# Experts stage of a diffusion-backbone kernel: transposes of gathered rows and of scaled sums dealt out between blocks of product matmuls instead of issued in two bursts

## The chip, the cores and the metric

The kernel runs on one core of one Trainium2 chip. The metric is the device time of one execution in microseconds (us). The kernel before was timed three times: 3714.07, 3715.53 and 3716.66 us, median 3715.53 us.

## The reference, cut to what matters

The program is one layer of a hybrid diffusion backbone on 2048 latent tokens and 128 context tokens of width 1024: modulation, attention and retention, output projection, then expert-choice routed SwiGLU experts and a final norm. The change touches only the experts:

```python
cap = CAPACITY_FACTOR * T // N_EXPERTS          # 256 latent rows, 16 context rows
aff = softmax(h @ w_router); gates, idx = top_k(aff.T, cap)
xg = h[idx]                                     # gather the rows of an expert
a = xg @ w_gate[e]; u = xg @ w_up[e]            # 1024 x 1024 each
y = (silu(a) * u) @ w_down[e]
y = y * gates
out = zeros.at[idx].add(y)                      # scatter back; 16 experts
```

## The kernel before, in words

`experts` handles 16 experts one after the other. Each engine has its own instruction stream and its own body per expert; body 0 and body 15 are written out, bodies 1 to 14 are a hardware loop (`over_experts`). SLOTS is 272: 256 latent rows and 16 context rows of one expert, held in ROWS = 128, 128 and 16.

**Weights.** An expert's three 1024x1024 matrices arrive in PER = 12 blocks of 256 columns, through a ring of 4 buffers `raw`. Blocks 0 to 7 alternate gate and up, blocks 8 to 11 are down. SP issues the loads. ACT rounds a block to `w_hi` (`split`, L2224) and DVE makes the rest `w_lo` (`split`, L2274), three blocks ahead of TensorE. ACT's split of block n+3 waits until the products of block n-1 are done, since they use the same buffer.

**Products.** For each block TensorE does two column halves, each of 8 chunks times three passes (`three_pass`, L92 to L94), so 48 matmuls of 128x272. The halves of an expert are numbered q = 0 to 23 and take six PSUM banks in turn. ACT takes silu of the gate halves (L2251), DVE multiplies with the up halves (L2295), ACT and DVE make `h_hi` (L2254) and `h_lo` (L2298), which are the input of blocks 8 to 11. Those are evicted by ACT to `yT` (L2263).

**Two bursts.** After block 7 TensorE runs `turn_rows(e + 1)`: 8 steps of three transposes (L2163) from `xg` to two PSUM banks `ps_t` used in turn; ACT modulates each into `xT` (L2232), then makes `x_hi` (L2236), and DVE `x_lo` (L2279). After block 11 TensorE runs the sums: 6 steps of four transposes (L2210) from `yT` to the same two banks; DVE multiplies each with the gates into `yg` (L2309). A step of either kind waits for the eviction of the step that had its bank.

**GpSimd.** POOL gathers rows by indirect DMA (`gather`, three DMAs, L2136) and scatters `yg` with addition (three DMAs, L2147). Its stream is, in this order and unchanged by the change:

```python
gather(0)
for e in range(NE):
    if e + 1 < NE:
        gather(e + 1)                   # waits x_turned >= (e + 1) * DC
    pool.wait_ge(yg_ok, (e + 1) * 6)    # all six sums of expert e
    ...                                 # scatter of expert e, 3 DMAs
```

`x_turned` counts row steps, so gather(e + 1) waits until the rows of expert e have left `xg`, and it stands behind the scatter of expert e - 1 in POOL's stream.

Of the kernel before, what the change touches and what calls it, by code (L numbers as in the profile page):

```python
# [6 lines left out]
P = 128  # L7
D = 1024
DC = D // P
# [20 lines left out]
NE = 16  # L30
FF = 1024
FC = FF // P
# [2025 lines left out]
def experts(nc, g, a, s):  # L2058

    with ExitStack() as ctx:  # L2060
# [31 lines left out]

        NP = 3 * FF // P
        assert NP % BANKS == 0 and PER % RING == 0

        def over_experts(eng, body):
            body(0, False)
            with eng.Fori(1, NE - 1) as e:
                body(e, False)
            body(NE - 1, True)  # L2100
# [49 lines left out]

        @block.tensor
        def _(pe):
            def turn_rows(e):
                pe.wait_ge(xg_in, (e + 1) * 48)
                for c in range(DC):
                    b = c % 2
                    if c >= 2:
                        pe.wait_ge(xT_ok, e * 2 * DC + (c - 1) * 2)
                    elif not (isinstance(e, int) and e == 0):
                        pe.wait_ge(xT_ok, e * 2 * DC)  # L2160
                        pe.wait_ge(yg_ok, (e - 1) * 6)
                    for n, m in enumerate(ROWS):
                        ins = nc.tensor.transpose(ps_t[b][:, n * P:n * P + m], xg[0:m, n, c * P:(c + 1) * P],  # L2163
                                                  g["ident"][0:m, 0:m])
                    ins.then_inc(x_turned, 1)

            def load_products(e, n, x_h, x_l):

                pe.wait_ge(w_hi_ok, e * PER + n + 1)
                pe.wait_ge(w_lo_ok, e * PER + n + 1)  # L2170
                for half_at in range(2):
                    q = 2 * n + half_at
                    free_bank(e, q)
                    for c in range(DC):
                        r = slice(half_at * P, (half_at + 1) * P)
                        ins = three_pass(nc, ps[q % BANKS][:, 0:SLOTS], w_hi[n % RING][:, c, r], w_lo[n % RING][:, c, r],
                                         x_h[:, c, :], x_l[:, c, :], c == 0, c == DC - 1)
                    ins.then_inc(mm_done, 1)

            def free_bank(e, q):  # L2180

                q -= BANKS
                if q < 0:
                    return
                if q < 2 * FC:

                    pe.wait_ge(prod_ok, e * FC + (q // 4) * 2 + q % 2 + 1)
                else:
                    pe.wait_ge(yT_ok, e * 2 * DC + (q - 2 * FC + 1) * 2)

            def body(e, last):
                pe.wait_ge(x_hi_ok, e + 1)
                pe.wait_ge(x_lo_ok, e + 1)
                for n in range(8):
                    load_products(e, n, x_hi, x_lo)
                if not last:
                    turn_rows(e + 1)
                pe.wait_ge(h_hi_ok, (e + 1) * 4)
                pe.wait_ge(h_lo_ok, (e + 1) * 4)
                for n in range(8, PER):  # L2200
                    load_products(e, n, h_hi, h_lo)
                pe.wait_ge(yT_ok, (e + 1) * 2 * DC)
                for q in range(6):
                    n, half_at = q // 2, q % 2
                    m = ROWS[n]
                    if q < 2:
                        pe.wait_ge(xT_ok, (e + 2) * 2 * DC if not last else (e + 1) * 2 * DC)
                    pe.wait_ge(yg_ok, e * 6 + max(q - 1, 0))
                    for c in range(4):
                        ins = nc.tensor.transpose(ps_t[q % 2][0:m, c * P:(c + 1) * P], yT[:, half_at * 4 + c, n * P:n * P + m],  # L2210
                                                  g["ident"][:, :])
                    ins.then_inc(y_turned, 1)

            turn_rows(0)
            over_experts(pe, body)

        @block.scalar
        def _(act):
            def split(e, n):

                act.wait_ge(w_in[n % RING], (e * (PER // RING) + n // RING + 1) * 16)
                if not (isinstance(e, int) and e == 0 and n < RING):
                    act.wait_ge(mm_done, (e * PER + n - RING + 1) * 2)
                nc.scalar.activation(w_hi[n % RING][:, :, :], raw[n % RING][:, :, :], ACT.Copy).then_inc(w_hi_ok, 1)  # L2224

            def rows(e):
                if not (isinstance(e, int) and e == 0):
                    act.wait_ge(x_lo_ok, e)
                for c in range(DC):
                    act.wait_ge(x_turned, e * DC + c + 1)  # L2230
                    for lo, hi, who in ((0, CAP, LAT), (CAP, SLOTS, CTX)):
                        nc.scalar.activation(xT[:, c, lo:hi], ps_t[c % 2][:, lo:hi], ACT.Identity,  # L2232
                                             bias=g["mod"][:, SHIFT2 + c, who:who + 1],
                                             scale=g["gain"][:, 1, c, who:who + 1]).then_inc(xT_ok, 1)
                act.wait_ge(xT_ok, (e + 1) * 2 * DC)
                nc.scalar.activation(x_hi[:, :, :], xT[:, :, :], ACT.Copy).then_inc(x_hi_ok, 1)  # L2236

            for n in range(AHEAD):
                split(0, n)
            rows(0)  # L2240

            def body(e, last):
                for n in range(PER):
                    if not (last and n + AHEAD >= PER):
                        split(e, n + AHEAD)
                    if n < 8 and n % 2 == 0:
                        for half_at in range(2):
                            q = 2 * n + half_at
                            act.wait_ge(mm_done, e * NP + q + 1)
                            act.wait_ge(prod_ok, e * FC + n if isinstance(n, int) else 0)  # L2250
                            nc.scalar.activation(act_g[half_at][:, :], ps[q % BANKS][:, 0:SLOTS], ACT.Silu).then_inc(silu_ok, 1)  # L2251
                    elif n < 8:
                        act.wait_ge(prod_ok, e * FC + n + 1)
                        nc.scalar.activation(h_hi[:, n - 1:n + 1, :], hT[:, :, :], ACT.Copy).then_inc(h_hi_ok, 1)  # L2254
                    else:
                        for half_at in range(2):
                            q = 2 * n + half_at
                            c = q - 2 * FC
                            act.wait_ge(mm_done, e * NP + q + 1)
                            if c == 0:  # L2260
                                act.wait_ge(y_turned, e * 6)
                            for lo, hi, who in ((0, CAP, LAT), (CAP, SLOTS, CTX)):
                                nc.scalar.activation(yT[:, c, lo:hi], ps[q % BANKS][:, lo:hi], ACT.Copy,  # L2263
                                                     scale=g["mod"][:, GATE2 + c, who:who + 1]).then_inc(yT_ok, 1)
                    if n == 7 and not last:
                        rows(e + 1)

            over_experts(act, body)

        @block.vector  # L2270
        def _(dve):
# [10 lines left out]
                split(0, n)  # L2282
            rows(0)

            def body(e, last):
                for n in range(PER):
                    if not (last and n + AHEAD >= PER):
                        split(e, n + AHEAD)
                    if n < 8 and n % 2:
                        dve.wait_ge(h_lo_ok, e * 4 + n // 2)  # L2290
                        for half_at in range(2):
# [5 lines left out]
                        dve.wait_ge(h_hi_ok, e * 4 + n // 2 + 1)  # L2297
                        nc.vector.tensor_tensor(h_lo[:, n - 1:n + 1, :], hT[:, :, :], h_hi[:, n - 1:n + 1, :].bitcast(F32),  # L2298
                                                ALU.subtract).then_inc(h_lo_ok, 1)
                    if n == 7 and not last:  # L2300
                        rows(e + 1)
                dve.wait_ge(y_out, e * 48)
                for q in range(6):
                    n, half_at = q // 2, q % 2
                    m = ROWS[n]
                    dve.wait_ge(y_turned, e * 6 + q + 1)
                    gate = g["gates"][0:m, e, n:n + 1] if isinstance(e, int) else \
                        g["gates"][0:m, bass.ds(e, 1), n:n + 1].rearrange("p a n -> p (a n)")
                    nc.vector.tensor_scalar(yg[0:m, n, half_at * 512:(half_at + 1) * 512], ps_t[q % 2][0:m, :], gate, None, ALU.mult)\  # L2309
                        .then_inc(yg_ok, 1)  # L2310

            over_experts(dve, body)

        blocks.close()
        k.clear()
# [132 lines left out]
```

## Time and profile before

| | |
|---|---|
| median of three runs | 3715.53 us |
| span of the profiled execution | 3714.3 us, mean granted TensorE clock 0.930 |
| TensorE matmul busy | 3218.3 us, 87% |
| DVE busy | 1898.2 us, 51% |
| ACT busy | 1684.9 us, 45% |
| POOL busy | 411.5 us, 11% |

Times within the trace count from the start of the span; this one execution's span is within the range of the three timed runs, and no other time of its own is shown. PE is TensorE's matmul side, PEld its weight loads, DVE the vector engine, ACT the scalar engine, POOL GpSimd, SP the engine that issues weight DMAs. PEclk is the granted TensorE clock as a share of full speed. The experts stage takes from 2251 to 3642 us.

### The profile page before, as it was taken

How to read it: one execution, taken by the hardware profiler on the slowest of the kernel's cores; microseconds unless marked ns; L12 is line 12 of the kernel's file. 1: busy time of each engine (PE TensorE's matmuls, PEld its weight loads, DVE VectorE, ACT ScalarE, POOL GpSimd, SP SyncE). 2: the span in 40 equal slices, each digit the busy share in tenths (PEclk: the TensorE clock that was granted, in tenths of full speed). 3: DMA queues.
4: the chain of work that ended last, by engine and by line, in shares of the span. 5: the costliest groups of instructions: out<-in, count | busy, mean ns of one | idle time of the engine just before them, and what ended most of it. 6: DMA issues, size and time to landing. Idle time of an engine off the chain costs nothing. (4 is left out here: it accounts for less than half of the span.)

```text
span 3714.3 us, 60620 instructions
## 1 busy us (share of the span) xinstructions
PE 3218.3 (87%) x21856; PEld 2937.0 (79%) x21856; DVE 1898.2 (51%) x3485; ACT 1684.9 (45%) x3239; POOL 411.5 (11%) x400
## 2 busy tenths in 40 slices
PE   6999985679999999998699558999999999999991
PEld 6788874568888888888588547998999999999891
DVE  2222217467777877777333474444444444444443
ACT  2222212457676676676333005444444444444542
POOL 0233324300000000000000000111111111111101
PEclk9999998789999999999799558999999999999996
DMA  5112124310000000000344005555555555555535
GB/s 209 58 57 76 57 71 130 110 36 23 24 25 25 25 25 25 25 25 20 117 150 147 23 15 191 172 171 171 160 175 174 183 173 169 170 169 170 166 114 210
DMA packets 307599, 393.69 MB, mean 106 GB/s; under 512 B 13808, under 2 KB 263872, under 8 KB 306496
## 3 DMA queue, kind: packets, MB, share of 16 engines
q1 hardware_dynamic: 293680, 338.64, 27.9%
q0 software_dynamic: 10240, 35.66, 3.8%
q10 hardware_dynamic: 3600, 18.35, 1.2%
q8 instruction: 48, 0.79, 0.1%
q14 instruction: 31, 0.25, 0.0%
HBM read 318.68 MB, written 74.06 MB: 106 GB/s over the span
## 5 line engine op out<-in xcount | busy, mean ns | idle before, releaser
L2274 DVE TENSOR_TENSOR e_w_lo<-e_raw,e_w_hi 128x2048 fp32r<-128x2048 f32 x192 | 439.8, 2290 | 458.3 <-ACT e_w_hi L2224 458.3
L92 PE MATMUL e_ps<-e_x_hi,e_w_hi 128*128 128x272 f32 x2048 | 595.2, 291 | 7.9 <-issue 7.9
L94 PE MATMUL e_ps<-e_x_hi,e_w_lo 128*128 128x272 f32 x2048 | 593.7, 290 | 0.0
L93 PE MATMUL e_ps<-e_x_lo,e_w_hi 128*128 128x272 f32 x2048 | 591.7, 289 | 0.0
L1467 DVE TENSOR_TENSOR a_pT_lo<-a_ps_t,a_pT_hi 128x512 fp32r<-128x512 f32 (+1 forms) x648 | 381.1, 605 | 176.7 <-ACT a_pT_hi L1367 174.5
L1367 ACT ACTIVATE a_pT_hi<-a_ps_t 128x512 fp32r<-128x512 f32 (+1 forms) x648 | 329.3, 529 | 269.2 <-PE a_ps_t L1237 251.6
L2224 ACT ACTIVATE e_w_hi<-e_raw 128x2048 fp32r<-128x2048 f32 x192 | 366.0, 1906 | 164.4 <-DMA e_raw<-in_w_gate 160.0
L1227 PE MATMUL a_ps_s<-a_keys,a_qT 128*128 128x448 f32 (+2 forms) x1296 | 355.6, 388 | 79.3 <-ACT a_prob L1359 78.5
L92 PEld LDWEIGHTS e_ps<-e_x_hi,e_w_hi 128*128 128x128 f32 x2048 | 386.8, 189 | 11.7 <-issue 11.5
L93 PEld LDWEIGHTS e_ps<-e_x_lo,e_w_hi 128*128 128x128 f32 x2048 | 387.1, 189 | 0.0
L94 PEld LDWEIGHTS e_ps<-e_x_hi,e_w_lo 128*128 128x128 f32 x2048 | 386.5, 189 | 0.0
L1442 DVE TENSOR_REDUCE a_mx<-a_ps_s 128x1 f32<-128x896 f32 (+2 forms) x392 | 350.3, 894 | 8.8 <-PE a_ps_s L1227 8.7
L1359 ACT ACTIVATE a_prob<-a_ps_s,a_nm 128x896 f32<-128x896 f32 (+2 forms) x392 | 336.2, 858 | 14.8 <-DVE a_nm L1450 14.6
L1237 PE MATMUL a_ps_t<-ident,a_prob 128*128 128x128 f32 x2184 | 311.0, 275 | 12.4 <-ACT a_attT L1375 4.9
L92 PE MATMUL e_ps<-e_h_hi,e_w_hi 128*128 128x272 f32 x1024 | 311.9, 305 | 2.0 <-ACT e_h_hi L2254 2.0
L1227 PEld LDWEIGHTS a_ps_s<-a_keys,a_qT 128*128 128x128 f32 x1296 | 217.7, 192 | 115.9 <-ACT a_prob L1359 104.9
L94 PE MATMUL e_ps<-e_h_hi,e_w_lo 128*128 128x272 f32 x1024 | 308.4, 301 | 0.0
L93 PE MATMUL e_ps<-e_h_lo,e_w_hi 128*128 128x272 f32 x1024 | 308.1, 301 | 0.0
L1255 PE MATMUL a_ps_o<-a_pT_hi,a_vals 128*128 128x256 f32 x1092 | 300.6, 303 | 2.7 <-ACT a_o_sum L1379 2.0
L1237 PEld LDWEIGHTS a_ps_t<-ident,a_prob 128*128 128x128 f32 x2184 | 252.4, 141 | 36.4 <-DVE a_pT_lo L1467 9.4
L1255 PE MATMUL a_ps_o<-a_pT_lo,a_vals 128*128 128x256 f32 x1092 | 278.6, 283 | 0.0
L92 PE MATMUL p_psP<-w_in_hi,p_hhi 128*128 128x512 f32 (+1 forms) x680 | 254.4, 374 | 4.7 <-DVE p_hlo L414 4.7
(269 smaller groups left out, 5592.1 us busy)
## 6 DMA issues: line engine op xcount, KB each, us to landing
e_raw<-in_w_gate SPq DMA_DIRECT2D x64, 1024.0 KB, 5.2
e_raw<-in_w_up SPq DMA_DIRECT2D x64, 1024.0 KB, 5.2
e_raw<-in_w_down SPq DMA_DIRECT2D x64, 1024.0 KB, 5.6
a_wm<-in_w_mod SPq DMA_DIRECT2D x32, 512.0 KB, 4.0
s_ret<-p_pr SPq DMA_DIRECT2D x17, 768.0 KB, 3.6
m_raw<-in_w_in ACTq DMA_DIRECT2D x8, 1152.0 KB, 7.0
o_cT<-s_ct SPq DMA_DIRECT2D x17, 512.0 KB, 4.8
s_x<-o_x SPq DMA_DIRECT2D x17, 512.0 KB, 5.0
```

What stands on the lines that cost most here:

```text
L92: nc.tensor.matmul(out, w_hi, x_hi, start=first, stop=False)
L93: nc.tensor.matmul(out, w_hi, x_lo, start=False, stop=False)
L94: return nc.tensor.matmul(out, w_lo, x_hi, start=False, stop=last)
L1227: ins = nc.tensor.matmul(ps_s[:, b, 0:w], qT[:, h, :], keys[:, part, h // QPK, src:src + w], start=(part == 0), stop=(part == 1))
L1237: ins = nc.tensor.transpose(ps_t[b][:, c % 4, :], prob[h % 2][:, c * P:(c + 1) * P], g["ident"][:, :])
L1255: ins = nc.tensor.matmul(ps_o[:, :, :], vals[:, src, grp * GROUP // QPK, :, :].rearrange("p d f -> p (d f)"), part[grp % 2][:, c, :, :], s ...
L1359: nc.scalar.activation(seg_probs(i, h, seg), seg_scores(seg, seg_width(i, seg)), ACT.Exp, bias=nm[:, h % 2:h % 2 + 1], scale=scale, accum_ ...
L1367: nc.scalar.activation(out, ps_t[b][:, 0:out.shape[1], :], ACT.Copy).then_inc(hi_kept, 1)
L1442: nc.vector.tensor_reduce(mx[:, h % 2, seg:seg + 1], seg_scores(seg, seg_width(i, seg)), AXY, ALU.max)\
L1467: nc.vector.tensor_tensor(pT_lo[h // 2 % 2][:, out, h % 2, :], ps_t[b][:, 0:m, :], pT_hi[h // 2 % 2][:, out, h % 2, :].bitcast(F32), ALU.s ...
L2224: nc.scalar.activation(w_hi[n % RING][:, :, :], raw[n % RING][:, :, :], ACT.Copy).then_inc(w_hi_ok, 1)
L2274: nc.vector.tensor_tensor(w_lo[n % RING][:, :, :], raw[n % RING][:, :, :], w_hi[n % RING][:, :, :].bitcast(F32), ALU.subtract).then_inc(w_ ...
```

## The change

TensorE's, ACT's and DVE's streams of the experts are rewritten; SP's and POOL's are not. The rows of the next expert are transposed two steps at a time after blocks 3, 4, 5 and 7. The sums of an expert are transposed two steps at a time after blocks 0, 1 and 2 of the next expert's body (after the loop for the last one). ACT's and DVE's parts follow at the head of the next block's turn, behind the split. The one wait for all of h before block 8 becomes a wait for three quarters of it before chunk 0 and for the rest before chunk 6 of that block. The wait for banks 0 to 5 of a new expert, which the old wait on `yT` before the sums covered, is now explicit.

```diff
+        SUMS_AFTER = {0: (0, 1), 1: (2, 3), 2: (4, 5)}
+        ROWS_AFTER = {3: (0, 1), 4: (2, 3), 5: (4, 5), 7: (6, 7)}
 # TensorE
-            def turn_rows(e):
-                pe.wait_ge(xg_in, (e + 1) * 48)
-                for c in range(DC):
+            def turn_rows(e, c):
+                b = c % 2
+                if c == 0:
+                    pe.wait_ge(xg_in, (e + 1) * 48)
...
+            def turn_sums(e, q):
+                n, half_at = q // 2, q % 2
+                m = ROWS[n]
+                if q == 0:
+                    pe.wait_ge(yT_ok, (e + 1) * 2 * DC)
+                    pe.wait_ge(xT_ok, (min(e + 2, NE) if isinstance(e, int) else e + 2) * 2 * DC)
+                if q >= 2:
+                    pe.wait_ge(yg_ok, e * 6 + q - 1)
+                for c in range(4):
+                    ins = nc.tensor.transpose(...)
+                ins.then_inc(y_turned, 1)
...
+                        if q == 2 * FC and c in (0, DC - 2):
+                            pe.wait_ge(h_hi_ok, e * 4 + 3 + c // (DC - 2))
+                            pe.wait_ge(h_lo_ok, e * 4 + 3 + c // (DC - 2))
...
-                for n in range(8):
-                    load_products(e, n, x_hi, x_lo)
-                if not last:
-                    turn_rows(e + 1)
-                pe.wait_ge(h_hi_ok, (e + 1) * 4)
-                pe.wait_ge(h_lo_ok, (e + 1) * 4)
-                for n in range(8, PER):
-                    load_products(e, n, h_hi, h_lo)
-                pe.wait_ge(yT_ok, (e + 1) * 2 * DC)
-                for q in range(6):
...
+                for n in range(PER):
+                    load_products(e, n, *((x_hi, x_lo) if n < 8 else (h_hi, h_lo)))
+                    if not (isinstance(e, int) and e == 0):
+                        for q in SUMS_AFTER.get(n, ()):
+                            turn_sums(e - 1, q)
+                    if not last:
+                        for c in ROWS_AFTER.get(n, ()):
+                            turn_rows(e + 1, c)
 # ACT, in the loop over blocks n, behind split(e, n + AHEAD)
+                    if not last:
+                        for c in ROWS_AFTER.get(n - 1, ()):
+                            rows(e + 1, c)
+                        if n == 8:
+                            rows_hi(e + 1)
 # DVE, in the loop over blocks n, behind split(e, n + AHEAD)
+                    if not (isinstance(e, int) and e == 0):
+                        for q in SUMS_AFTER.get(n - 1, ()):
+                            sums(e - 1, q)
```

## Rows read from the trace of the kernel before

**Rows 1.** Windows of bodies 0, 1-14, 15: length, PE busy, PEclk, DMA share, GB/s.

```profile
2251.48:2340.47 88.99, 85.89 (x625) 0.94 0.43 145
2340.47:3559.44 1218.97, 1166.52 (x8738) 0.97 0.55 170
3559.44:3641.50 82.06, 78.22 (x602) 0.98 0.28 78
```

**Rows 2.** Waits of PE, 13 middle bodies: total us, times, longest.

```profile
PE e_ps_t L2163 <- ACT e_xT L2232: 19.6, 39, 1.1
PE e_ps_t L2210 <- ACT e_yT L2263: 12.0, 13, 1.0
PE e_ps_t L2210 <- DVE e_yg L2309: 10.8, 26, 0.5
```

**Rows 3.** Timeline, PE, one body: start, duration, instruction, [idle before <-releaser].

```profile
2601.80 0.36 PE L92 MATMUL e_ps<-e_x_hi,e_w_hi 128*128 128x272 f32 x1 [0.17 <-issue]
...
2650.31 1.07 PE L2163 MATMUL e_ps_t<-ident,e_xg 128*128 128x128 f32 x6
2652.49 1.31 PE L2163 MATMUL e_ps_t<-ident,e_xg 128*128 128x128 f32 x6 [1.11 <-ACT e_xT L2232]
...
2657.18 0.59 PE L92 MATMUL e_ps<-e_h_hi,e_w_hi 128*128 128x272 f32 x1
2657.57 0.43 PE L93 MATMUL e_ps<-e_h_lo,e_w_hi 128*128 128x272 f32 x1
2657.80 0.43 PE L94 MATMUL e_ps<-e_h_hi,e_w_lo 128*128 128x272 f32 x1
```

**Rows 4.** Windows, behind the row burst: length, five engines' busy, PEclk, DMA, GB/s.

```profile
2657.20:2662.00 4.80, 4.80 (x22) 4.80 (x22) 1.81 (x1) 4.71 (x5) 0.00 (x0) 0.50 0.00 0
```

**Rows 5.** Timeline, PEld and PE, sums burst ending that body.

```profile
2684.71 0.86 PEld L2210 LDWEIGHTS e_ps_t<-ident,e_yT 128*128 128x128 f32 x8 [1.11 <-issue]
2684.74 1.07 PE L2210 MATMUL e_ps_t<-ident,e_yT 128*128 128x128 f32 x8 [0.92 <-ACT e_yT L2263]
...
2689.38 0.36 PE L92 MATMUL e_ps<-e_x_hi,e_w_hi 128*128 128x272 f32 x1 [0.17 <-issue]
```

**Rows 6.** Timeline, ACT and DVE, behind blocks 2 and 3 of that body.

```profile
2620.24 0.40 ACT L2251 ACTIVATE e_act<-e_ps 128x272 f32<-128x272 f32 x1 [2.63 <-PE e_ps L94]
...
2622.47 2.29 DVE L2274 TENSOR_TENSOR e_w_lo<-e_raw,e_w_hi 128x2048 fp32r<-128x2048 f32 x1 [2.93 <-ACT e_w_hi L2224]
...
2626.38 0.44 DVE L2295 TENSOR_TENSOR e_hT<-e_act,e_ps 128x272 f32<-128x272 f32 x1 [1.27 <-PE e_ps L94]
...
2629.35 2.29 DVE L2274 TENSOR_TENSOR e_w_lo<-e_raw,e_w_hi 128x2048 fp32r<-128x2048 f32 x1 [1.08 <-ACT e_w_hi L2224]
```

**Rows 7.** Timeline, DVE and POOL, start of that body, and the final scatter.

```profile
2601.13 1.40 DVE L2309 TENSOR_SCALAR e_yg<-e_ps_t,gates 16x512 f32<-16x512 f32 x2 [0.15 <-PE e_ps_t L2210]
2602.45 2.27 DVE L2274 TENSOR_TENSOR e_w_lo<-e_raw,e_w_hi 128x2048 fp32r<-128x2048 f32 x1
2602.80 3.41 POOL L2147 DMA_INDIRECT s_x<-e_yg,token  x1 [74.61 <-DVE e_yg L2309]
...
2610.02 1.03 POOL L2136 DMA_INDIRECT e_xg<-s_xn,token  x1 [0.30 <-issue]
...
2613.79 0.85 POOL L2136 DMA_INDIRECT e_xg<-s_xn,token  x1 [0.30 <-issue]
...
3642.19 1.57 POOL L2147 DMA_INDIRECT s_x<-e_yg,token  x1 [74.54 <-DVE e_yg L2309]
```

**Rows 8.** Tile view of e_xg, issues of 2246-2250, then of 2600-2640.

```profile
DMA to landing us min/median/max: 4.3/5.0/5.1
...
DMA to landing us min/median/max: 6.5/7.6/8.1
```

**Rows 9.** Timeline, PE, body 15, between blocks 7 and 8.

```profile
3607.81 0.29 PE L94 MATMUL e_ps<-e_x_hi,e_w_lo 128*128 128x272 f32 x1
3610.12 0.36 PE L92 MATMUL e_ps<-e_h_hi,e_w_hi 128*128 128x272 f32 x1 [2.02 <-ACT e_h_hi L2254]
```

More of the change, by code:

```diff
@@ L2152, in _ @@
         def _(pe):
-            def turn_rows(e):
-                pe.wait_ge(xg_in, (e + 1) * 48)
-                for c in range(DC):
[L2156 to L2165, printed above, removed]
+            def turn_rows(e, c):
+                b = c % 2
+                if c == 0:
+                    pe.wait_ge(xg_in, (e + 1) * 48)
+                if c >= 2:
+                    pe.wait_ge(xT_ok, e * 2 * DC + (c - 1) * 2)
+                elif not (isinstance(e, int) and e <= 1):
+                    pe.wait_ge(yg_ok, (e - 1) * 6)
+                elif e == 1:
+                    pe.wait_ge(xT_ok, 2 * DC)
+                for n, m in enumerate(ROWS):
+                    ins = nc.tensor.transpose(ps_t[b][:, n * P:n * P + m], xg[0:m, n, c * P:(c + 1) * P],
+                                              g["ident"][0:m, 0:m])
+                ins.then_inc(x_turned, 1)
+            def turn_sums(e, q):
[7 more added lines that the diff above has]
+                for c in range(4):
+                    ins = nc.tensor.transpose(ps_t[q % 2][0:m, c * P:(c + 1) * P], yT[:, half_at * 4 + c, n * P:n * P + m],
+                                              g["ident"][:, :])
+                ins.then_inc(y_turned, 1)
             def load_products(e, n, x_h, x_l):
@@ L2180, in free_bank @@
             def free_bank(e, q):
+                if q < BANKS:
+                    if not (isinstance(e, int) and e == 0):
+                        pe.wait_ge(yT_ok, (e - 1) * 2 * DC + (q + 2 * DC // 2 - BANKS + 1) * 2)
+                    return
                 q -= BANKS
-                if q < 0:
-                    return
                 if q < 2 * FC:
@@ L2193, in body @@
                 pe.wait_ge(x_lo_ok, e + 1)
-                for n in range(8):
-                    load_products(e, n, x_hi, x_lo)
-                if not last:
-                    turn_rows(e + 1)
-                pe.wait_ge(h_hi_ok, (e + 1) * 4)
-                pe.wait_ge(h_lo_ok, (e + 1) * 4)
-                for n in range(8, PER):
-                    load_products(e, n, h_hi, h_lo)
-                pe.wait_ge(yT_ok, (e + 1) * 2 * DC)
-                for q in range(6):
[L2204 to L2214, printed above, removed]
+                for n in range(PER):
[6 more added lines that the diff above has]
+                            turn_rows(e + 1, c)
+            for c in range(DC):
+                turn_rows(0, c)
             over_experts(pe, body)
+            for q in range(6):
+                turn_sums(NE - 1, q)
         @block.scalar
@@ L2224, in split, with rows, rows_hi @@
                 nc.scalar.activation(w_hi[n % RING][:, :, :], raw[n % RING][:, :, :], ACT.Copy).then_inc(w_hi_ok, 1)
-            def rows(e):
-                if not (isinstance(e, int) and e == 0):
[L2228 to L2235, printed above, removed]
+            def rows(e, c):
+                if c == 0 and not (isinstance(e, int) and e == 0):
+                    act.wait_ge(x_lo_ok, e)
+                act.wait_ge(x_turned, e * DC + c + 1)
+                for lo, hi, who in ((0, CAP, LAT), (CAP, SLOTS, CTX)):
+                    nc.scalar.activation(xT[:, c, lo:hi], ps_t[c % 2][:, lo:hi], ACT.Identity,
+                                         bias=g["mod"][:, SHIFT2 + c, who:who + 1],
+                                         scale=g["gain"][:, 1, c, who:who + 1]).then_inc(xT_ok, 1)
+            def rows_hi(e):
+                act.wait_ge(xT_ok, (e + 1) * 2 * DC)
+                if not (isinstance(e, int) and e == 0):
+                    act.wait_ge(mm_done, (e - 1) * NP + 2 * FC)
                 nc.scalar.activation(x_hi[:, :, :], xT[:, :, :], ACT.Copy).then_inc(x_hi_ok, 1)
@@ L2239, in _ @@
                 split(0, n)
-            rows(0)
+            for c in range(DC):
+                rows(0, c)
+            rows_hi(0)
             def body(e, last):
@@ L2264, in body @@
                                                      scale=g["mod"][:, GATE2 + c, who:who + 1]).then_inc(yT_ok, 1)
-                    if n == 7 and not last:
-                        rows(e + 1)
             over_experts(act, body)
@@ L2283, in _, with sums @@
             rows(0)
+            def sums(e, q):
+                n, half_at = q // 2, q % 2
+                m = ROWS[n]
+                if q == 0 and not (isinstance(e, int) and e == 0):
+                    dve.wait_ge(y_out, e * 48)
+                dve.wait_ge(y_turned, e * 6 + q + 1)
+                gate = g["gates"][0:m, e, n:n + 1] if isinstance(e, int) else \
+                    g["gates"][0:m, bass.ds(e, 1), n:n + 1].rearrange("p a n -> p (a n)")
+                nc.vector.tensor_scalar(yg[0:m, n, half_at * 512:(half_at + 1) * 512], ps_t[q % 2][0:m, :], gate, None, ALU.mult)\
+                    .then_inc(yg_ok, 1)
             def body(e, last):
@@ L2288, in body @@
                         split(e, n + AHEAD)
+                    if not (isinstance(e, int) and e == 0):
+                        for q in SUMS_AFTER.get(n - 1, ()):
+                            sums(e - 1, q)
                     if n < 8 and n % 2:
@@ L2299, in body @@
                                                 ALU.subtract).then_inc(h_lo_ok, 1)
-                    if n == 7 and not last:
+                    if n == 8 and not last:
                         rows(e + 1)
[L2302 to L2310, printed above, removed]
             over_experts(dve, body)
+            for q in range(6):
+                sums(NE - 1, q)
         blocks.close()
```

## The prediction, made before the changed kernel ran

> **What bounds the kernel now.** I read the page first: TensorE's matmul side is busy 87% of the span, DVE 51%, ACT 45%. The change lies in the experts, so I cut that stage by body [rows 1]: bodies 1 to 14 take 1218.97 us, 87.07 us each. The reader is to see that PE is busy in nearly all of it. The waits of PE [rows 2] then say what is not work: over 13 bodies 19.6 us for ACT's eviction of row transposes, 12.0 us for `yT` and 10.8 us for DVE's eviction of sums. No wait for a weight block is among them, so TensorE's order is the bound, and DMA, ACT and DVE run ahead of it.
>
> The timeline of one body gives the parts. Blocks 0 to 7 run from 2601.80 to 2650.31 [rows 3]: 48.51 us, 6.06 us a block of 48 matmuls, 0.126 us each; twelve blocks make 72.8 us. The row burst holds TensorE from 2650.31 to 2657.18, 6.9 us. The sums burst takes 2684.74 to 2689.38 and 0.92 us of idle time before it, 5.6 us [rows 5]. That leaves 87.07 - 72.8 - 6.9 - 5.6 = 1.8 us. It is the clock: behind the row burst the granted clock is 0.50 for 4.8 us, the 1.2 GHz level [rows 4], and matmuls start 0.23 us apart (2657.57, 2657.80) instead of 0.126 [rows 3]; 4.8 x (1 - 0.126/0.23) = 2.2 us in this body.
>
> **The change: what goes.** The 48 transposes stay. Dense, eight sum transposes are loaded in 0.86 us [rows 5], so a group of two sum steps costs 0.9 us, three groups 2.7. Six row transposes take 1.07 us by the end of the last [rows 3], of which the next matmul overlaps a part: 1.0 a group, four groups 4.0. The bounds for a group are 0.9 and 1.31 us (the six that took 1.31 with a wait inside), for seven groups 6.3 and 9.2; I take 6.7, since the groups now find their banks free. About 0.3 us of the loop's return stays [rows 3, 5]. Without any new wait a body would be 72.8 + 6.7 + 0.3 = 79.8 us, 7.3 less than now, the drop of the clock included: 1 us of transposes between products does not leave TensorE idle.
>
> **The change: what it adds at no cost, and the cover.** The evictions move on ACT and DVE, not their number. Before sum step 2 TensorE now needs DVE's first sum. DVE reaches it behind its split, which ends 4.8 us behind the end of a block (block 2 ends at 2601.80 + 18.18 = 2619.98, the split at 2624.76 [rows 6]), so the sum is there at 5.5, and TensorE asks at 0.9 + 6.06 = 7.0. Cover 1.5 us; gone, it would cost what the sum is late by. Row steps 2 on need an eviction one block old. The wait for h: from the last matmul of block 7 to the first of block 8 the chain takes 2.3 us when nothing covers it [rows 9]. Now 1.0 us of row transposes and 18 matmuls that need only three quarters of h (2.3 us) lie over it, 3.3 in all. I take 0. The wait for banks at the start of a body asks for evictions that are two blocks or more behind, except the last, and costs nothing.
>
> **The change: what it makes late.** POOL's stream is not changed, and this decides. Gather(e + 1) stands behind the scatter of e - 1, and that waits for all six sums of e - 1. Until now the sums ended a body, and the rows were wanted 48 us later. Now in body e the last two sums follow block 2, and the first row step, which waits for all three DMAs of gather(e + 1), follows block 3. With the end of block 2 as zero:
>
> - DVE's split of block 6 ends at 4.8 and the two sums, 1.40 us, at 6.2. POOL starts 0.27 behind them (2602.53 to 2602.80 [rows 7]): 6.45.
> - From first scatter to first gather POOL took 7.22 us (2602.80 to 2610.02). The first scatter took 3.41 us beside DVE's split of 2602.45, the one at the very end, with DVE idle, 1.57 [rows 7]. In the new place no split runs at 6.45, so 7.22 - 1.84 = 5.4, and the gather could begin at 11.8.
> - Block 3 now ends at 0.9 + 6.06 = 7.0. Before, it ended at 2626.04 and DVE's split of block 7 ran from 2629.35 to 2631.64 [rows 6], so it now runs from 10.3 to 12.6, and holds the gather till 12.6, as the split of 2602.45 held the scatter. Between first and third gather lay 3.77 us [rows 7], with a split beside them for part of it; unheld I estimate 2.5 from that, so the third is issued at 15.0.
> - The third lands 6.5 us later, 21.5. Landing was 4.3 to 5.1 us behind an issue with no scatter ahead, 6.5 to 8.1 with one [rows 8]; a scatter is ahead here, but fewer weight loads run, since the ring is full while TensorE waits, so I take the low end of the second row.
>
> TensorE asks at 7.0 and gets the rows at 21.5: a wait of 14.5 us. Behind it in TensorE's stream stand the row transposes and block 4 and all that follows; ACT's evictions, and SP's loads through the ring, wait with it, so nothing catches up. An idle stretch of this length will also bring the granted clock to 0.50; 4.8 us at it cost 2.2 us [rows 4]. I take 2.2, between 1.5 and 3.0.
>
> The Trainium skill speaks to one step of this. Its page "SBUF — State Buffer", section "Who interferes with whom", says that tensor_tensor with both inputs in SBUF contends with reads by GpSimd, but was seen not to stall the issue of DMAs. The split is such an instruction, and here the trace differs (3.41 against 1.57 us). By the page's rule the gather would not be held, land 0.7 us sooner, and the total be some 10 us less.
>
> **The sum.** Bodies 1 to 14: 79.8 + 14.5 + 2.2 = 96.5 us, 9.4 more than 87.07, 132 in all. Body 0 has no stall, because gather(1) is issued right behind the turning of the first rows, and its sums move to body 1: -7.3 - 2.7 = -10.0. Body 15 takes 82.06 us [rows 1] and gains three sum groups (+2.7) and loses the bare wait for h, 2.0 us [rows 9], with about 1.5 us of low clock behind it: -0.8. Together 132 - 10.8 = +121. The profiled span of 3714.3 becomes 3835; the median of the runs is 1.2 us above that span, so 3836 us.
>
> The bounds together: the landing at its shortest (third issue at 14.3 with no hold, 4.3 us), clock 1.5 and transposes 6.3 give a wait of 11.6, a body of 92.5 and a total of 3780. POOL as slow as it was (10.99 us from first scatter to third gather), landing 8.1, clock 3.0 and transposes 9.2 give 18.6, a body of 103.9 and 3943.
>
> **Rivals.**
> - *The rows are there in time.* Then only the gain is left: 14 x 7.3 + 10.8 = 113 us, 3602. It would need the six gather and scatter issues off the path between sums and rows. For it: those that were late before, evictions and clock, do go. The point at which it decides: a wait plus clock loss under 7.3 us, thus rows landed by 12 to 14, when by the sum above POOL has barely begun to gather. Against it: POOL's order in the trace, three scatters and then three gathers, in every body. 8%.
> - *The wait is about as long as the gain.* It needs everything at its shortest and another 4 us less. 3715. 3%.
> - *The cover over h fails too.* The wait of body 15 (2.0 us, with 1.5 of clock) then comes in 15 bodies on top of the stall: 3836 + 52 = 3888. For it: that place showed a wait as soon as the burst was absent [rows 9]. Against it: 1.0 us of room, and the split wait was made for it. 7%.
> - *The late gather as summed*, 3780 to 3943 with 3836 as its middle: 82%.
>
> **Numbers.** A measurement of this kernel tells about 0.2% from no change, 7 us. Faster is the first rival, 0.08; the same 0.02; slower 0.90. The range of 8 in 10 is 3785 to 3900: it holds the third rival and leaves out the first, the second, and the ends at which all bounds meet.
>
> **What would show it.** Right: a wait of PE for the DMA into `e_xg` some 13 to 17 us long, 14 times; POOL's first scatter a few us into block 3 and the third gather about 9 us behind it; clock at 0.50 at the start of block 4; no waits of L2163 for ACT nor of L2210 for DVE; groups of 0.9 to 1.0 us. Wrong: bodies near 80 us, no wait for `e_xg`, or a stall that stands before block 8 or in front of the sums. If the wait is there but the total is not, the term to look at is the landing time.

## The result, and the profile after

The changed kernel takes 3853.32 us (median of 4 runs, 3848.84 to 3856.32); the kernel before takes 3714.8 us (median of 4). The ratio is 1.0372, with a 95% interval of 1.0357 to 1.0387: 3.7% slower, +138.5 us. 3836 us was forecast. The profiled execution has a span of 3854.6 us and a mean granted clock of 0.91 (0.930 before).

The windows view of the changed kernel, PE alone, cut into body 0, bodies 1 to 14 and body 15 (window, length, PE busy and count, PEclk, DMA share, GB/s), answers to [rows 1]:

```profile
2253.17:2331.63 78.46, 78.46 (x601) 0.98 0.46 150
2331.63:3700.90 1369.27, 1154.86 (x8739) 0.91 0.48 152
3700.90:3781.50 80.60, 79.06 (x626) 1.00 0.33 93
```

Body 0 is 10.5 us shorter than before, body 15 1.5 us. Bodies 1 to 14 now take 1369.27 / 14 = 97.8 us instead of 87.07, and 14 x 10.7 = 150 us is more than the whole loss; the other two bodies give 12 us back. The mean clock, which was 0.97 in bodies 1 to 14, is 0.91.

The waits of PE over those 14 bodies answer to [rows 2] (engine, instruction, what it waited for: total, times, longest). It is the whole list:

```profile
PE e_ps_t L2167 <- DMA e_xg<-s_xn,token: 214.4, 14, 16.2
```

The evictions that TensorE used to wait for are gone from it. One wait has taken their place, once per body, 214.4 / 14 = 15.3 us: the first row step waits for the gather. One body's timeline of PE, the end of block 3 and the start of block 4, answers to [rows 3]:

```profile
2652.57 0.29 PE L94 MATMUL e_ps<-e_x_hi,e_w_lo 128*128 128x272 f32 x1
2667.59 1.74 PE L2167 MATMUL e_ps_t<-ident,e_xg 128*128 128x128 f32 x6 [14.74 <-DMA e_xg<-s_xn,token]
2669.26 0.60 PE L92 MATMUL e_ps<-e_x_hi,e_w_hi 128*128 128x272 f32 x1
2669.65 0.43 PE L93 MATMUL e_ps<-e_x_lo,e_w_hi 128*128 128x272 f32 x1
2669.88 0.43 PE L94 MATMUL e_ps<-e_x_hi,e_w_lo 128*128 128x272 f32 x1
```

After the idle stretch the six transposes take 1.74 us instead of 1.07, and matmuls start 0.23 us apart: TensorE resumes at 1.2 GHz. The windows view of the wait, of the stretch behind it and of the rest of the body (engines PE, PEld, DVE, ACT, POOL, then PEclk, DMA share, GB/s) answers to [rows 4]. The clock falls inside the wait, is low for most of the 5.9 us behind it, and then is at full speed till the end of the body:

```profile
2652.50:2667.60 15.10, 0.36 (x4) 0.15 (x3) 3.45 (x3) 2.46 (x2) 7.52 (x6) 0.60 0.98 272
2667.60:2673.50 5.90, 5.90 (x28) 5.17 (x29) 0.00 (x0) 1.64 (x4) 0.00 (x0) 0.58 0.00 0
2673.50:2722.50 49.00, 49.00 (x382) 47.84 (x382) 21.50 (x14) 26.05 (x40) 0.00 (x0) 1.00 0.39 128
```

POOL's and DVE's timelines of the same body show why the rows are late (they answer to [rows 7]):

```profile
2650.41 1.39 DVE L2317 TENSOR_SCALAR e_yg<-e_ps_t,gates 16x512 f32<-16x512 f32 x2
2652.08 1.61 POOL L2149 DMA_INDIRECT s_x<-e_yg,token  x1 [88.95 <-DVE e_yg L2317]
2654.00 1.57 POOL L2149 DMA_INDIRECT s_x<-e_yg,token  x1 [0.30 <-issue]
2655.87 1.32 POOL L2149 DMA_INDIRECT s_x<-e_yg,token  x1 [0.30 <-issue]
2655.94 2.29 DVE L2297 TENSOR_TENSOR e_w_lo<-e_raw,e_w_hi 128x2048 fp32r<-128x2048 f32 x1 [1.08 <-ACT e_w_hi L2239]
2657.50 1.63 POOL L2138 DMA_INDIRECT e_xg<-s_xn,token  x1 [0.30 <-issue]
2659.43 0.96 POOL L2138 DMA_INDIRECT e_xg<-s_xn,token  x1 [0.30 <-issue]
2660.69 0.85 POOL L2138 DMA_INDIRECT e_xg<-s_xn,token  x1 [0.30 <-issue]
```

Here is the chain without a gap. The last sums end at 2651.80 (2650.41 + 1.39), the first scatter is issued at 2652.08, when block 3 is all but done, the third gather at 2660.69, and TensorE starts at 2667.59. While the gathers travel, SP issues one weight load, and the DMA engines are busy for 0.98 of the wait (the window from 2652.50 above):

```profile
2658.26 0.37 SPq L2120 DMA_DIRECT2D e_raw<-in_w_down  x1
```

### The profile page after: what moved, and what is told of

Same layout as the page of the kernel before. It is cut to its first block and busy times, and to the rows that moved or that the text cites. A ratio compares the mean times of both kernels' runs of the same rounds, so it can differ in the third digit from the quotient of the medians.

```text
span 3854.6 us, 60704 instructions
## 1 busy us (share of the span) xinstructions
PE 3201.1 (83%) x21856; PEld 2942.9 (76%) x21856; DVE 1897.4 (49%) x3485; ACT 1679.8 (44%) x3239; POOL 376.3 (10%) x400
## 5 line engine op out<-in xcount | busy, mean ns | idle before, releaser
L92 PE MATMUL e_ps<-e_x_hi,e_w_hi 128*128 128x272 f32 x2048 | 616.2, 301 | 5.5 <-issue 5.5
L94 PE MATMUL e_ps<-e_x_hi,e_w_lo 128*128 128x272 f32 x2048 | 605.8, 296 | 0.0
L93 PE MATMUL e_ps<-e_x_lo,e_w_hi 128*128 128x272 f32 x2048 | 602.9, 294 | 0.0
L92 PEld LDWEIGHTS e_ps<-e_x_hi,e_w_hi 128*128 128x128 f32 x2048 | 400.2, 195 | 7.2 <-issue 5.5
L93 PEld LDWEIGHTS e_ps<-e_x_lo,e_w_hi 128*128 128x128 f32 x2048 | 400.8, 196 | 0.0
L94 PEld LDWEIGHTS e_ps<-e_x_hi,e_w_lo 128*128 128x128 f32 x2048 | 398.8, 195 | 0.0
L92 PE MATMUL e_ps<-e_h_hi,e_w_hi 128*128 128x272 f32 x1024 | 298.5, 291 | 0.0
L94 PE MATMUL e_ps<-e_h_hi,e_w_lo 128*128 128x272 f32 x1024 | 296.7, 290 | 0.0
L93 PE MATMUL e_ps<-e_h_lo,e_w_hi 128*128 128x272 f32 x1024 | 295.1, 288 | 0.0
L2167 PE MATMUL e_ps_t<-ident,e_xg 128*128 128x128 f32 (+1 forms) x384 | 80.5, 303 | 233.3 <-DMA e_xg<-s_xn,token 229.0
```

The costliest lines, as they stand in the source:

```text
L92: nc.tensor.matmul(out, w_hi, x_hi, start=first, stop=False)
L93: nc.tensor.matmul(out, w_hi, x_lo, start=False, stop=False)
L94: return nc.tensor.matmul(out, w_lo, x_hi, start=False, stop=last)
```

## The experiments

e1, e5, e6 and e7 change GpSimd's stream, the others leave it alone. Each time is the median of its runs; before is 3714.4 to 3714.8 us beside them.

**e1: the gather in front of the scatter.** TensorE's, ACT's and DVE's streams are those of the changed kernel.

```diff
             gather(0)
+            gather(1)
             for e in range(NE):
-                if e + 1 < NE:
-                    gather(e + 1)
+                if e + 2 < NE:
+                    gather(e + 2)
                 pool.wait_ge(yg_ok, (e + 1) * 6)
```

> Only GpSimd's stream differs from the changed kernel: gather(e + 2) is issued ahead of the wait for the sums of expert e and its scatter, so it follows the turning of the rows of e + 1. Theory A (the rows come late because the gather stands behind the scatter in GpSimd's stream): all 14 waits for e_xg go, with them the low clock behind them; bodies 1 to 14 take 79.8 to 80.2 us instead of 97.8, total 3853 - 14 x 17.8 = 3604 us. Rival B (the gather's transfer is slow in its new place, among weight loads, or the dealt transposes themselves cost the time): waits of several us stay, total above 3750.

Measured: 3598.82 us, ratio to before 0.9692 (0.9676 to 0.9708). PE's windows, bodies 1 to 14 and body 15:

```profile
2327.27:3443.20 1115.93, 1115.93 (x8739) 1.00 0.60 185
3443.20:3524.00 80.80, 79.04 (x625) 1.00 0.32 93
```

PE is busy for all of 1115.93 us, 79.71 us a body, at full clock throughout. 254 us against the changed kernel hang on the place of three DMAs in POOL's stream. The half of rival B by which the dealt transposes cost the time is refuted. The half about a slow transfer is not tested here, because the gather now runs at another place in the body; e5 bears on it. The run also confirms the prediction's sum without the stall (79.8 us a body, 3602 us in all), and is 3.1% faster than before. A group of row steps between two blocks, in PE's timeline of e1:

```profile
2593.09 0.30 PE L94 MATMUL e_ps<-e_x_hi,e_w_lo 128*128 128x272 f32 x1
2593.22 1.07 PE L2168 MATMUL e_ps_t<-ident,e_xg 128*128 128x128 f32 x6
2594.22 0.39 PE L92 MATMUL e_ps<-e_x_hi,e_w_hi 128*128 128x272 f32 x1
```

From 2593.22 to 2594.22, 1.0 us, as summed; the products before and behind it start on time.

**e2, e3, e4: the rows asked for one, two and three blocks later.** POOL's stream stays as in the changed kernel. In e3 and e4 `x_hi` and `x_lo` are made one and two blocks later too.

```diff
-        ROWS_AFTER = {3: (0, 1), 4: (2, 3), 5: (4, 5), 7: (6, 7)}
+        ROWS_AFTER = {4: (0, 1), 5: (2, 3), 6: (4, 5), 7: (6, 7)}   # e2
+        ROWS_AFTER = {5: (0, 1), 6: (2, 3), 7: (4, 5), 8: (6, 7)}   # e3
+        ROWS_AFTER = {6: (0, 1), 7: (2, 3), 8: (4, 5), 9: (6, 7)}   # e4
```

> GpSimd's stream as in the changed kernel; row steps follow blocks 4, 5, 6 and 7 instead of 3, 4, 5 and 7. Theory A: the rows land at the same time in the body, TensorE asks one block (6.06 us) later, the wait is 15.3 - 6.1 = 9.2 us; total 3853 - 85 = 3768 us, if the clock loss stays. Rival B (dealt transposes cost, not the wait): no change, 3853 us.

> Row steps follow blocks 5, 6, 7 and 8 (x_hi and x_lo one block later). Theory A: wait 15.3 - 12.1 = 3.2 us; total 3683 us if the granted clock still falls behind a wait of 3 us, 3645 us if it doesn't. Rival B: 3853 us.

> Row steps follow blocks 6, 7, 8 and 9. Theory A: the rows have landed 2.9 us before TensorE asks; no wait, total 3604 us as with the gather issued first. Rival B: 3853 us. If it ends above 3604 by some tens, the row steps in blocks 8 and 9 disturb something else (ACT's eviction of yT).

Measured: 3772.65 us, 3673.97 us and 3599.18 us (ratios to before 1.0158, 0.9895 and 0.9689; intervals 1.0141 to 1.0175, 0.9879 to 0.9912, 0.9672 to 0.9705). The wait of PE for `e_xg` in e2, then in e3 (e4 has none), each from its own list of waits:

```profile
PE e_ps_t L2167 <- DMA e_xg<-s_xn,token: 132.6, 14, 10.0
```

```profile
PE e_ps_t L2167 <- DMA e_xg<-s_xn,token: 48.3, 14, 4.5
```

Per body 15.3, 9.5, 3.5 and 0 us: each block of 6.06 us takes 5.8 and 6.0 off, so the rows land at a fixed time behind the sums, some 22.3 us behind block 2, and the wait is that time less the time at which TensorE asks. Theory A holds at every dose, and the theory that dealt transposes cost time at none. e2 and e4 came within 5 us of what was expected; e3 lies between its two clock cases. Three of its bodies, in the windows view of PE:

```profile
2326.40:2411.50 85.10, 81.43 (x627) 0.98 0.57 175
2411.50:2496.90 85.40, 82.19 (x626) 0.96 0.56 174
2496.90:2579.80 82.90, 79.96 (x627) 1.00 0.57 179
```

The granted clock fell in the first two and stayed at full speed in the third, whose idle time (82.90 - 79.96 = 2.9 us) was the shortest of the three. Read over all 14 bodies of e3, it fell during, or within 2 us behind, each of the twelve waits of 2.98 to 4.46 us, and not at the two of 2.87 and 2.94.

**e5: the gather behind the sums but in front of the scatter.**

```diff
             gather(0)
+            gather(1)
             for e in range(NE):
-                if e + 1 < NE:
-                    gather(e + 1)
                 pool.wait_ge(yg_ok, (e + 1) * 6)
+                if e + 2 < NE:
+                    gather(e + 2)
```

> GpSimd waits for the six sums of expert e as in the changed kernel, then issues gather(e + 2) ahead of the scatter of e instead of behind it. It splits the 15.3 us wait: if the whole chain counts (sums, three scatter issues, the scatter's data in front of the gather's), the gather now starts 6.5 us behind block 2, its third issue is at 9.0, and with a landing of 5 us it is there at 14.0, against 7.0: wait 7 us, total 3853 - 14 x 8.3 = 3737 us. If only the place behind the sums counts and the scatter costs nothing, the wait stays at 15 us and the total at 3853.

Measured: 3726.12 us, ratio 1.0034 (1.0021 to 1.0047), 11 us below what was expected. Its list of waits has, over the 14 bodies:

```profile
PE e_ps_t L2168 <- DMA e_xg<-s_xn,token: 91.4, 14, 7.0
```

That is 6.5 us a body. So of the 15.3 us, 8.8 come of having the scatter's three DMAs in front of the gather; 6.5 are left when only the sums stand in front. The first and third gather of one body of e5, and the weight load behind them:

```profile
2619.42 1.02 POOL L2138 DMA_INDIRECT e_xg<-s_xn,token  x1 [79.76 <-DVE e_yg L2318]
2622.01 0.92 POOL L2138 DMA_INDIRECT e_xg<-s_xn,token  x1 [0.30 <-issue]
2625.61 0.37 SPq L2120 DMA_DIRECT2D e_raw<-in_w_down  x1
```

The tile view of `e_xg` in that body gives the landing of the three, here for e5 and then for the changed kernel:

```profile
DMA to landing us min/median/max: 4.9/5.1/5.1
```

```profile
DMA to landing us min/median/max: 6.8/7.4/7.9
```

The 8.8 us add up. Three scatter issues with their gaps are 5.4 (2652.08 to 2657.50), and the split beside the first gather is 0.6 (1.63 against 1.02). The rest is slower landing: averaged over the 14 bodies, the third gather landed 7.35 us behind its issue in the changed kernel and 4.60 in e5, 2.75 us apart.

Why it landed later stays open. Two things differ, and no run separates them: the scatters' data in front of it, and the weight load. That load is issued 0.8 us behind the first gather in the changed kernel (2658.26 against 2657.50), and 3.6 us behind the third in e5 (2625.61 against 2622.01).

**e6, e7: the cover over h.** Both start from e1. e6 waits for all of h before chunk 0 of block 8; e7 moves the last row steps away from there.

```diff
-                        if q == 2 * FC and c in (0, DC - 2):
-                            pe.wait_ge(h_hi_ok, e * 4 + 3 + c // (DC - 2))
-                            pe.wait_ge(h_lo_ok, e * 4 + 3 + c // (DC - 2))
+                        if q == 2 * FC and c == 0:                       # e6
+                            pe.wait_ge(h_hi_ok, (e + 1) * 4)
+                            pe.wait_ge(h_lo_ok, (e + 1) * 4)
...
-        ROWS_AFTER = {3: (0, 1), 4: (2, 3), 5: (4, 5), 7: (6, 7)}
+        ROWS_AFTER = {3: (0, 1), 4: (2, 3), 5: (4, 5), 6: (6, 7)}       # e7
```

> As e1, but all of h is waited for before chunk 0 of block 8, not three quarters of it there and the rest before chunk 6. If the cover over h is 1.0 us of row transposes plus 18 matmuls (2.3 us) against a chain of 2.3 us, 1.0 us is left as cover and a wait of 1.2 us comes in bodies 0 to 14 and 2.0 in body 15: 3599 + 20 = 3619 us; 3642 if the granted clock falls behind each. If the transposes alone cover it: 3599 us.

> As e1, but row steps follow blocks 3, 4, 5 and 6, so no transposes stand between blocks 7 and 8. Body 15, which has none there either, showed no wait with the split wait for h. If 18 matmuls (2.3 us) cover the chain of 2.3 us: no change, 3599 us (within 3). If they don't: 1 to 2 us in each of 15 bodies, 3615 to 3630 us.

Measured: e6 3622.76 us (ratio 0.9752, 0.9738 to 0.9765), e7 3600.86 us (0.9697, 0.9683 to 0.971; no different from e1). The list of waits of e6 and its PE timeline at that place:

```profile
PE e_ps L92 <- DVE e_h_lo L2337: 20.7, 16, 2.1
```

```profile
2629.65 1.07 PE L2168 MATMUL e_ps_t<-ident,e_xg 128*128 128x128 f32 x6
2631.97 0.36 PE L92 MATMUL e_ps<-e_h_hi,e_w_hi 128*128 128x272 f32 x1 [1.25 <-DVE e_h_lo L2337]
```

So the split wait is worth 24 us of e1's gain: the list has 20.7 us of waits, 1.25 us in the body shown and 2.1 in body 15, and the transposes between blocks 7 and 8 are not needed as cover once it is there. The windows view of PE over bodies 1 to 14 of e6, then over body 15, has the clock at 1.00; neither the waits of 1.25 us nor that of 2.1 brought it down:

```profile
2332.30:3466.10 1133.80, 1116.37 (x8738) 1.00 0.58 182
3466.10:3546.00 79.90, 76.77 (x610) 1.00 0.32 94
```

**e8, e9: one half of the change alone**, POOL's stream as before. In e8 the rows are dealt out and the sums are a burst at the end of the body; in e9 the sums are dealt out and the rows a burst.

```diff
 # e8, on TensorE (DVE's sums move to the end of its body likewise)
-                    if not (isinstance(e, int) and e == 0):
-                        for q in SUMS_AFTER.get(n, ()):
-                            turn_sums(e - 1, q)
...
+                for q in range(6):
+                    turn_sums(e, q)
 # e9
-        ROWS_AFTER = {3: (0, 1), 4: (2, 3), 5: (4, 5), 7: (6, 7)}
+        ROWS_AFTER = {7: tuple(range(8))}
```

> Rows dealt out as in the changed kernel (blocks 3, 4, 5, 7), sums in one burst at the end of the body as before; GpSimd's stream as before. Theory A: the scatter and the gather are then issued at the start of the body, the rows land about 19.6 us into it and TensorE asks at 24.3: no wait for e_xg. Bodies 79.7 - 2.7 + 5.6 = 82.6 us, total 3599 + 44 = 3643 us. So the sums' move alone makes the gather late. Rival B (the rows' move alone is enough to make them late): waits of 5 us or more, total above 3710.

> The other half alone: sums dealt out as in the changed kernel, all eight row steps after block 7; GpSimd's stream as in the changed kernel. By then the rows have landed (22 us behind block 2, TensorE asks at 31), so no wait for e_xg. But ACT's evictions of the rows now stand behind its split of block 11, which starts only when block 7 is done: the first eviction starts 3.3 us into the burst, eight steps of it take 6.2 us (4.54 + 1.65 before), so the burst takes 9.5 to 10 us instead of 6.9, with 2 to 3 us of low clock behind it. Bodies 72.8 + 2.7 + 0.3 + 9.8 + 2.5 = 88 us, total near 3599 + 15 x 8.4 = 3725 us. If the burst takes 6.9 as before: 3680 us. If sums dealt out make the rows late wherever they stand: above 3800.

Measured: e8 3647.59 us (ratio 0.982, 0.9805 to 0.9835), e9 3696.5 us (0.9952, 0.9935 to 0.9968). Neither has a wait for `e_xg` in bodies 1 to 14. Each half alone is faster than before, by 1.8% and by 0.5%; only both together put the scatter between the sums and rows that are wanted 7 us later. e8 came within 5 us of what was expected. In e9 the burst and the evictions that it waits for, from the timelines of PE and ACT:

```profile
2646.27 1.07 PE L2167 MATMUL e_ps_t<-ident,e_xg 128*128 128x128 f32 x6
2647.60 1.89 ACT L2239 ACTIVATE e_w_hi<-e_raw 128x2048 fp32r<-128x2048 f32 x1
2649.40 6.80 ACT L2246 ACTIVATE e_xT<-e_ps_t,mod,gain 128x256 f32<-128x256 f32 x16
2650.25 5.09 PE L2167 MATMUL e_ps_t<-ident,e_xg 128*128 128x128 f32 x18 [2.91 <-ACT e_xT L2246]
2655.27 0.60 PE L92 MATMUL e_ps<-e_h_hi,e_w_hi 128*128 128x272 f32 x1
```

The burst takes 9.0 us where it took 6.9, since ACT's split of block 11 now stands in front of the evictions. The total missed 3725 us by 28: I had 9.8 us for the burst, and 2.5 us of low clock where 86.2 - 72.8 - 2.7 - 0.3 - 9.0 = 1.4 are left; bodies took 86.2 us, not 88.

## Why the prediction was right, point by point

- *The wait*: 14 of them, 15.3 us against 14.5. The chain came out so in the body shown: last sum to first scatter 0.28 us (0.27), first scatter to first gather 5.4 (5.4), first scatter to third gather 8.6 (8.55), the first gather held by the split of block 7 (1.63 us, until 0.9 behind the split's end), third gather to TensorE 6.9 (6.5). That body's wait, 14.74 us, is one of the shorter. Over all 14 bodies third gather to TensorE is 7.5 us, and that is where the missing 0.8 us lie. The reason given for the low end of the landing, that few weight loads would run, did not hold: one is issued 0.8 us behind the first gather (2658.26). e1 to e5 show by runs that this chain makes the wait; what slows the landing inside it is open.
- *The clock*: undersized. A body is 97.8 us; less 79.7 (e1) and 15.3 leaves 2.8 us for it, not 2.2. The forecast took over 4.8 us of low clock from the trace before; here the clock stayed low for 4.5 to 7.4 us behind the wait, 6.2 on average over the 14 bodies, and by the forecast's own formula 6.2 x (1 - 0.126/0.23) = 2.8. The body shown, with 5.0, is one of the shorter. This term (0.6) and the wait (0.8) less 0.1 for the transposes are 14 x 1.3 = 18 us; bodies 0 and 15 took 1.2 less than forecast. That is 17 of the 19 us between the span forecast (3835) and the profiled one (3854.6); the other 2 lie ahead of body 0 and behind body 15. The median of the runs is 17 above 3836.
- *Transposes and loop*: 7.0 us a body forecast, 79.71 - 72.8 = 6.9 in e1. No wait for evictions or banks came.
- *The cover over h*: held, with more room than argued. Without the transposes it holds as well (e7), with the old single wait it doesn't (e6). The third rival's price, 52 us, was too high by e6, 24 us, where the wait is partly covered and leaves the clock alone.
- *Body 0 and 15*: -10.5 and -1.5 us (by window ends set by hand, to some 0.3) against -10.0 and -0.8.
- *The hold of a DMA issue by DVE's split*: the trace after sides with the trace before. The scatter that took 3.41 us beside a split takes 1.61 without one, and the gather beside the split takes 1.63 instead of 1.03 us. The Trainium skill, page "SBUF — State Buffer", section "Who interferes with whom", says that `tensor_tensor` was not seen to stall DMAs; for these indirect DMAs both traces differ from it.
- *The first rival* (3602 us) had the gain right and the condition wrong: the rows are not there in time. In e1 and e4 they are, by an earlier gather and by a later use, and both take 3599 us. They beat both kernels.
- *The second rival* asked for 4 us less than the shortest of everything; from 3780 to 3715 us it is 65 / 14 = 4.6 us a body. That changes no chance.

## What to carry to other kernels

When a producer is moved later and a consumer earlier, follow every queue that links them, the engines that the edit doesn't touch too: here GpSimd's order (scatter, then gather) turned 7.3 us of gain per body into 10.7 of loss. Issue the load that has no need of the stored data in front of the wait for it, or ask for it later by as much as it is late; both gave the full gain. Work out each half of such a change alone and then both together: here each half gained, and only the pair lost.

## What the runs showed of the hardware

- The three DMAs of an indirect gather (272 rows) landed a median of 5.1 us behind their issue in a body of e5, where no scatter stood in front and the weight load came later. They took 7.4 in a body of the changed kernel, with three scatters in front on the same queue and a weight load issued 0.8 us behind the first. A scatter is not needed for such a landing. In the kernel before, the very first gather had none in front, but SP had issued four weight loads from 2223.40 to 2225.76, and it landed so:

```profile
DMA to landing us min/median/max: 7.7/7.8/8.0
```

- TensorE's granted clock stayed at full speed behind idle stretches of 1.25 us (e6). Behind waits of 2.9 to 4.5 us it fell in 12 bodies of 14 (e3), and it fell behind 15.3 us (the changed kernel). The length of one wait did not decide it alone. In body 15 the wait for h was 2.0 us before and 2.1 in e6; before, the clock then fell to 0.50 for 3.4 us, as the windows view shows, and in e6 it stayed at 1.00:

```profile
3611.00:3614.40 3.40, 3.40 (x17) 3.40 (x17) 2.29 (x1) 0.06 (x1) 0.00 (x0) 0.50 0.00 0
```

- What was left of a body after 79.7 us and the wait was 2.6 us with waits of 6.5 (e5: 88.86 - 79.71 - 6.53) and 2.8 with waits of 15.3: the clock's cost hardly grew with the length of the wait.
